# Backbone layer on eight cores: own tiles ahead of halo tiles, q and k projected from scaled x with the shift added as a bias

### What is the reference?

```python
mx = silu(c) @ w_mod + b_mod                 # sh1, sc1, gt1, sh2, sc2, gt2: 6 x 2048
hx = rmsnorm(x, norm1_g) * (1 + sc1) + sh1
q, k, v, g, lf, lb, cb, cc, cx = split(hx @ w_in)     # 512, 512, 1024, 1024, 16, 16, 3 x 1024
la_f = log_sigmoid(lf @ w_gate_f + b_gate_f) / 16     # la_b likewise
o = gla_bidir(q / sqrt(128), k, v, la_f, la_b, s_f, s_b)   # recurrences in both directions
mix = concat(rmsnorm(o) * gla_g * silu(g), cb * conv3(cc * cx))
x = x + gt1 * (mix @ w_out)
h2 = rmsnorm(x, norm2_g) * (1 + sc2) + sh2
x = x + gt2 * ((silu(h2 @ w_ffn_gate) * (h2 @ w_ffn_up)) @ w_ffn_down)
return rmsnorm(x, final_g)
```

### What does the change do?

The eight modulation jobs are reordered: three scale slabs (4, 5, 6), the q slab, the last scale slab (7), the k slab, three shift slabs (0, 1, 2), the first v slab, the last shift slab (3), the second v slab. The own tiles are normalised first and transposed to `hxT`; `xa` is `hxT` times the scale, and q and k are projected from `xa`. The shift's share of q and k is a product of the shift columns with the q and k slabs (`bias_of`), which is added as a per-row bias when q and k are copied from float32 to bf16. Some groups are split into 12 and 4 matmuls. A fourth slab buffer, in the place of the tile buffers `xt`, holds the q slab. The halo tiles are normalised in the second v slab's projection and projected after it. The 16 recurrence units run between the groups of the g slabs, where ScalarE also applies Silu to each group's result; the backward chain and the forward one run in the convolution slabs. The first three convolution channels' results go to a side buffer and are moved by a DMA.

```diff
-FIRST = [4, 0, 5, 1, 6, 2, 7, 3]
+PLACE = [0, 1, 2, 3, 0, 1, 2, 0, 2, 0, 2]
 NEAR = [3, 4, 2, 5, 1, 6, 0, 7]
+HELD = 6
...
-    for n in FIRST:
+    for n in (4, 5, 6):
         mod(n)
+    jobs.append(("q", 0, win[0], KC, 512))
+    mod(7)
+    jobs.append(("k", 0, win[1], KC, 512))
+    for n in (0, 1, 2):
+        mod(n)
+    jobs.append(("v", 0, win[2], KC, 512))
+    mod(3)
+    jobs.append(("v", 1, win[3], KC, 512))
+    behind = {("halo", 1): 16, ("halo", 2): 17, ("g", 0): 18, ("g", 1): 19, ("conv", 0): 12, ("conv", 2): 13, ("conv", 4): 14, ("conv", 5): 15,
+              ("conv", 7): 8, ("outproj", 0): 9, ("outproj", 1): 10, ("outproj", 2): 11}
+
+    def slab(kind, n, src, cols):
+        jobs.append((kind, n, src, KC, cols))
+        if (kind, n) in behind:
+            mod(behind[kind, n])
+
     for n in range(3):
-        jobs.append(("halo", n, win[1 + n], KC, 512))
-        mod(16 + n)
-    jobs.append(("q", 0, win[0], KC, 512))
-    mod(19)
-    jobs.append(("k", 0, win[1], KC, 512))
-    mod(12)
-    for kind, c0, mods in (("v", 2, (13, 14)), ("g", 4, (15, 8))):
-        for s in range(2):
-            jobs.append((kind, s, win[c0 + s], KC, 512))
-            mod(mods[s])
+        slab("halo", n, win[1 + n], 512)
+    for n in range(2):
+        slab("g", n, win[4 + n], 512)
     for ch in range(8):
-        jobs.append(("conv", ch, t["w_conv"][ch], KC, 384))
-        if ch < 3:
-            mod(9 + ch)
+        slab("conv", ch, t["w_conv"][ch], 384)
     for n in range(4):
-        jobs.append(("outproj", n, t["w_out"][n], KC, 512))
+        slab("outproj", n, t["w_out"][n], 512)
...
+    if kind == "v" and n == 1:
+        for t in range(NT):
+            steps.append(("group", t))
+            steps.append(("norm", NT + t))
+            if t >= 1:
+                steps.append(("turn", NT + t - 1))
+            if t == 5:
+                steps.append(("shift", 0))
+        steps += [("low", (0, 0)), ("low", (0, 1)), ("turn", 2 * NT - 1), ("shift", 1)]
     if kind == "halo":
         for j in range(NH):
             g = n * NH + j
             steps.append(("group", j))
-            if g % 2 == 0 and g // 2 < NT:
-                steps.append(("norm", NH + g // 2))
-            if g % 2 == 1 and 0 <= (g - 3) // 2 < NT:
-                steps.append(("turn", NH + (g - 3) // 2))
-            if g in (10, 18):
-                steps.append(("shift", (g - 10) // 8))
+            if g in (4, 5):
+                steps.append(("low", (1, g - 4)))
             if 9 <= g <= 16:
                 steps.append(("far", g - 9))
             if 8 <= g <= 15:
                 steps.append(("gate", g - 8))
-            if g == 22:
+            if g == 21:
                 steps.append(("state", "f"))
-    if kind in ("v", "g"):
-        for t in range(NT):
-            i = n * NT + t + (16 if kind == "g" else 0)
-            steps.append(("group", t))
+    if kind in ("g", "conv"):
+        for j in range(NT if kind == "g" else 6):
+            i = n * NT + j if kind == "g" else 16 + n * 6 + j
+            steps.append(("group", j))
+            if i == 0:
+                steps.append(("state", "b"))
             for part, lag in (("scores", 2), ("sums", 1), ("gate", 0)):
                 if 0 <= i - lag < 16:
-                    steps.append((part, *UNITS[i - lag]))
-            if kind == "g" and 18 <= i <= 30 and i % 2 == 0:
-                steps.append(("chain", NT - 1 - (i - 18) // 2))
-    if kind == "conv":
-        for j in range(6):
-            i = n * 6 + j
-            steps.append(("group", j))
-            if i >= 4 and i % 4 == 0 and i // 4 <= NT:
-                steps.append(("out", i // 4 - 1))
-            if i >= 1 and i % 4 == 1 and i // 4 < NT:
-                steps.append(("forward", i // 4))
+                    steps.append((part, UNITS[i - lag]))
+            if 17 <= i < 16 + NT:
+                steps.append(("chain", NT - 1 - (i - 17)))
+            if i >= 27 and (i - 27) % 4 == 0 and (i - 27) // 4 < NT:
+                steps.append(("out", (i - 27) // 4))
+            if i >= 24 and i % 4 == 0 and (i - 24) // 4 < NT:
+                steps.append(("forward", (i - 24) // 4))
     return steps
...
+def first_steps(n):
+
+    return {4: [("norm", 0), ("norm", 1), ("turn", 0), ("norm", 2), ("turn", 1)],
+            5: [("norm", 3), ("turn", 2), ("norm", 4), ("turn", 3), ("norm", 5), ("turn", 4)],
+            6: [("norm", 6), ("turn", 5), ("norm", 7), ("turn", 6), ("turn", 7)]}[n]
 
 
...
+            def q_part(j, ks):
+                slab, c, half = slab_of(job("q", 0))[0], j // 2, j % 2
+                if ks[0] == 0:
+                    bank("q", 0, j)
+                some(("q", 0, j), lambda k: slab[:, k, c * 128:(c + 1) * 128], lambda k: xa[:, k, half * 512:(half + 1) * 512], ks)
+
+            def v_part(t, ks):
+                slab = slab_of(job("v", 0))[0]
+                if ks[0] == 0:
+                    bank("v", 0, t)
+                some(("v", 0, t), lambda k: hxT[:, k, t * 128:(t + 1) * 128], lambda k: slab[:, k, :], ks)
+
+            def bias_of(kind):
+
+                i = job(kind, 0)
+                pe.wait_ge(V.sem, V.at("shT"))
+                mod("b" + kind, slab_of(i)[0], shT)
+                P.known[("job", i)] = P.n
+
+            def mod(n, slab, of):
                 ps = bank("mod", n)
                 for i in range(4):
                     for j in range(4):
-                        ins = pe.matmul(ps[32 * j:32 * j + 32, :], lhsT=scT[:, 4 * i + j, :], rhs=slab[:, 4 * i + j, :], start=(i == 0), stop=(i == 3))
+                        ins = pe.matmul(ps[32 * j:32 * j + 32, :], lhsT=of[:, 4 * i + j, :], rhs=slab[:, 4 * i + j, :], start=(i == 0), stop=(i == 3))
                 ins.then_inc(P.sem, P.tick("mod", n))
 
...
+                if kind == "mod" and n in (4, 5, 6):
+                    if n == 4:
+                        pe.wait_ge(ident_in, 16)
+                    for what, x in first_steps(n):
+                        if what == "turn":
                             transposes(("x", x), xn[x % 2], None, None)
-                        if n == FIRST[0]:
-                            pe.wait_ge(small2, 16 * 6)
-                        mod_columns(n)
-                elif kind == "halo":
+                    early_mod(n)
+                    if n == 4:
+                        pe.wait_ge(small2, 16 * 6)
+                    mod_columns(n)
+                elif kind == "q":
+                    landed(i)
+                    own_ready("xa", 2)
+                    for j in range(4):
+                        q_part(j, range(12))
+                elif kind == "mod" and n == 7:
+                    early_mod(n)
+                    for j in range(4, HELD):
+                        q_part(j, range(12))
+                    mod_columns(n)
+                    own_ready("xa", 3)
+                    for j in range(HELD):
+                        q_part(j, range(12, KC))
+                    for j in range(HELD, 8):
+                        q_part(j, range(KC))
+                elif kind == "k":
+                    landed(i)
+                    for j in range(8):
+                        c, half = j // 2, j % 2
+                        ps = bank(kind, n, j)
+                        sixteen(ps[:], (kind, n, j), lambda k: slab[:, k, c * 128:(c + 1) * 128], lambda k: xa[:, k, half * 512:(half + 1) * 512])
+                        if j in (2, 5):
+                            early_mod(j // 3)
+                        if j in (3, 6):
+                            mod_columns(j // 3 - 1)
+                elif kind == "mod" and n in (0, 1):
+                    continue
+                elif kind == "mod" and n == 2:
+                    early_mod(n)
+                    mod_columns(n)
+                elif kind == "v" and n == 0:
+                    landed(i)
+                    own_ready("hx", 2)
+                    for t in range(4):
+                        v_part(t, range(12))
+                elif kind == "mod" and n == 3:
+                    early_mod(n)
+                    for t in range(4, HELD):
+                        v_part(t, range(12))
+                    mod_columns(n)
+                    own_ready("hx", 3)
+                    for t in range(4):
+                        v_part(t, range(12, KC))
+                    bias_of("q")
+                    bias_of("k")
+                    for t in range(4, HELD):
+                        v_part(t, range(12, KC))
+                    mod_columns("bq")
+                    v_part(6, range(KC))
+                    mod_columns("bk")
+                    v_part(7, range(KC))
+                    P.known[("job", job("v", 0))] = P.n
+                elif kind == "mod":
+                    landed(i)
+                    mod(n, slab, scT)
+                    P.known[("job", i)] = P.n
+                elif kind == "v":
+                    landed(i)
                     for what, at in walk(kind, n):
```

(213 more changed lines are left out.)

290 lines of the change are left out of this document (129 added, 161 removed).

### What did one profiled run look like?

How to read it: one execution, slowest core, us unless ns; L and a number is a source line. 1 busy time by engine, 2 the same in 40 slices (tenths; PEclk the granted TensorE clock), 3 DMA queues, 4 the chain that set the end, 5 groups by cost and what they waited for, 6 DMA issues and landing times.

```text
span 1744.9 us, 21549 instructions; the slowest of 8 cores (1738.5 to 1744.9 us)
## 1 busy us (share of the span) xinstructions
PE 1614.1 (93%) x8194; PEld 770.7 (44%) x8194; DVE 483.0 (28%) x835; ACT 347.2 (20%) x692; POOL 277.2 (16%) x251
## 2 busy tenths in 40 slices
PE   0447999999999999998999999999999999999996
PEld 0323444455445444444444444444444444444442
DVE  0331431176245542235111221110220011220047
ACT  1242551155232311224001000001001000000124
POOL 1000000000000001342000252000351000540046
PEclk9999999999999999999999999999999999999998
DMA  9999975765878678453697345534354342465423
GB/s 169 217 194 203 219 126 97 129 109 96 151 122 145 111 174 170 79 97 74 106 146 126 70 85 97 87 59 73 69 91 82 73 85 36 73 105 89 80 85 150
DMA packets 51000, 198.29 MB, mean 114 GB/s; under 512 B 3420, under 2 KB 3796, under 8 KB 47444
## 3 DMA queue, kind: packets, MB, share of 16 engines
q0 software_dynamic: 43568, 159.59, 54.8%
q1 hardware_dynamic: 7332, 37.33, 6.3%
HBM read 348.10 MB, written 8.39 MB: 204 GB/s over the span
## 4 chain that ended last, share of the span: by engine, by line
PE 86%; DMA 9%; DVE 2%; issue 1%; ACT 1%; POOL 0%; SPq 0%; POOLq 0%; DVEq 0%; ACTq 0%
PE psf L378 61%; PE psf L640 14%; DMA slab<-w_mod 4%; PE psf L630 3%; DMA slab<-w_in 2%; DMA glagb<-gla_norm_g 2%; PE psf L610 2%; PE psf L385 1%; PE psf L372 1%; PE psf L453 1%; PE psf L395 1%; PE psf L404 0%; PE psf L392 0%; PE psf L411 0%; PE psf L438 0%
## 5 line engine op out<-in xcount | busy, mean ns | idle before, releaser
L378 PE MATMUL psf<-h2T,slab 128*128 128x512 bf16 x2688 | 582.0, 379 | 0.0
L378 PEld LDWEIGHTS psf<-h2T,slab 128*128 128x128 bf16 x2688 | 262.7, 98 | 319.2 <-issue 4.0
L1260 POOL TENSOR_TENSOR xres<-xres,etmp 128x512 f32<-128x512 f32 x160 | 212.9, 1336 | 241.8 <-DVE etmp L1100 241.8
L640 PE MATMUL psf<-slab,hT 128*128 128x512 bf16 x1152 | 249.1, 379 | 0.0
L378 PE MATMUL psf<-hxT,slab 128*128 128x512 bf16 x1024 | 225.2, 379 | 0.0
L881 ACT ACTIVATE sgate<-psf 128x512 bf16<-128x512 f32 x88 | 52.5, 597 | 779.9 <-PE psf L378 761.2
L1234 DVE TENSOR_TENSOR hT<-psf,sgate 128x512 bf16<-128x512 f32 x88 | 60.8, 691 | 481.3 <-PE psf L378 481.3
L1100 DVE TENSOR_TENSOR etmp<-psf,bc 128x512 f32<-128x512 f32 x160 | 110.0, 691 | 276.9 <-PE psf L640 174.0
L640 PEld LDWEIGHTS psf<-slab,hT 128*128 128x128 bf16 x1152 | 112.7, 98 | 135.9
L378 PEld LDWEIGHTS psf<-hxT,slab 128*128 128x128 bf16 x1024 | 99.4, 98 | 119.3 <-issue 4.3
L378 PE MATMUL psf<-slab,hxT 128*128 128x512 bf16 x512 | 115.1, 379 | 0.0
(11 more groups left out here) (182 smaller groups left out, 1008.5 us busy)
## 6 DMA issues: line engine op xcount, KB each, us to landing
slab<-w_mod POOLq DMA_DIRECT2D x24, 2048.0 KB, 18.1
slab<-w_ffn_gate POOLq DMA_DIRECT2D x11, 2048.0 KB, 15.4
slab<-w_ffn_up POOLq DMA_DIRECT2D x11, 2048.0 KB, 15.4
slab<-w_in POOLq DMA_DIRECT2D x9, 2048.0 KB, 27.9
slab<-w_ffn_down POOLq DMA_DIRECT2D x12, 1536.0 KB, 12.1
xt<-xs SPq DMA_DIRECT2D x16, 1024.0 KB, 12.0
slab<-w_conv POOLq DMA_DIRECT2D x8, 1536.0 KB, 21.1
xres<-xs SPq DMA_DIRECT2D x8, 1024.0 KB, 12.3
```

Source lines behind the costliest of these rows:

```text
L378: ins = pe.matmul(ps, lhsT=lhs(k), rhs=rhs(k), start=(k == 0), stop=(k == KC - 1))
L640: ins = pe.matmul(ps[:], lhsT=hT[:, c, t * 128:(t + 1) * 128], rhs=slab[:, c, :], start=(c == 0), stop=(c == nk - 1))
L1260: pool.tensor_tensor(out=x, in0=x, in1=etmp[added[0] % 2][:], op=ALU.add).then_inc(G.sem, G.tick("res", added[0]))
```

### What were the times without the change?

| what | value |
|---|---|
| time, median of 3 runs | 1747.06 us (1747.05 to 1748.49) |
| the profiled execution: its time, span of its slowest core | 1746.56 us, 1744.9 us |
| TensorE busy | 1614.1 us, 93% |
| VectorE, ScalarE, GpSimd busy | 483.0, 347.2, 277.2 us |
| TensorE busy tenths, first 6 of 40 slices of 43.6 us | 0 4 4 7 9 9 |
| DMA busy tenths, the same slices | 9 9 9 9 9 7 |
| DMA, GB/s, the same slices | 169 217 194 203 219 126 |
| own or halo tile (xt), 1 MB: from issue to landing, median | 12.0 us |
| granted TensorE clock, by slice | 9 tenths or more, up to the last slice |

### Did it help?

Change in run time: +2.5%.

| what | before | after |
|---|---|---|
| time, median | 1747.78 us | 1793.22 us |
| ratio of after to before, 95% interval | | 1.0254 (1.024 to 1.0268) |
| profiled execution: its time, span of its slowest core | 1746.56, 1744.9 us | 1791.21, 1789.7 us |

Both kernels were timed again side by side, which is why the figure before differs a little from the one above. The medians hold one disturbed run each (1875.44 and 1944.62 us); the ratio leaves them out. The change costs 2.5%, about 45 us, four times what I had forecast, and beyond the range.

What follows compares the result with a forecast made beforehand. The prediction took DMA to set the pace in the opening and ScalarE's step, with its table loads, to exceed TensorE's in the g slabs. Sum: 1747 - 1 + 11 + 1, about 1758 us, range 1736 to 1777.

Steps and rivals of the forecast that it cites:

- the opening 1 us better: Opening, up to the end of the second v slab: a net gain of about 1 us, the bias products' 8 us included.
- the g slabs 11 us worse: g slabs: sixteen steps, each 0.7 us longer on ScalarE than on TensorE, lose 11 us.
- the convolution slabs 1 us worse: Convolution slabs: being denser, they cost perhaps 1 us more in waits.
- one mechanism: g slabs: Silu and Exp alternate on ScalarE, each switch a table load of 1.28 us; loss 11 us.
- the failed step: Opening: second v slab ends near 277 us, with work done that the old kernel would finish near 278 us.
- The 8 us that I had charged for the products' work: Opening: the bias products (shift with q and k slabs) cost 8 us, counted within the net gain of about 1 us.
- ScalarE's step: g slabs: six operations of 0.6 us and two table loads, 6.2 us, 6.4 with gaps.
- TensorE's step: g slabs: 3.5 us plus 1.1 for a unit's sums and as much again for smaller products, 5.7 us.
- The strongest way to the other side: Opening and g slabs: q near 95 us, halo tiles hidden, g stage loses 5 us: 1738 us; chance of faster 0.30.

### Why was the forecast right in direction and wrong in size?

The forecast was 1758 us: the opening 1 us better, the g slabs 11 us worse, the convolution slabs 1 us worse. The kernel took 1793 us, where the one before took 1748. Direction and one mechanism were right; the size was not.

**Main cause of the measured outcome.** Three separate losses, each shown by taking it away alone: table switches in the g slabs (20 us), slabs held for the shift's product in the opening (18.5 us with the product left out too, 17 of them by the holding alone), and the first slab of the output projection landing late (9 us). With all three taken away the kernel took 1747.9 us, ratio 1.0002 to the one before. That kernel leaves out the product and Silu, so it flatters the change; even so the denser opening, which is what the change buys, shows no measurable gain, and the side effects are the 45 us.

**The opening: the failed step.** I said that the second v slab's stage ends near 277 us, and that this equals what the old kernel has done by 278 us. It ended at 293 (its low-rank products at 292.7). Up to 223 us it came nearly as I had worked it out (q from 105 us forecast, 107 measured; q and k done at 175, measured 175.6; first v slab done at 223, forecast and measured). What I left unpriced is when the second v slab lands. Its buffer is the k slab's, which stays held until the last of the shift slabs has been turned into columns and the product is issued, at 213 us. The load then shares the queues with two halo tiles and another slab and lands at 235, so TensorE does nothing for 12.7 us of the 16. I also let the chain of halo tiles start when their first load is issued; but ScalarE takes its instructions in order, the first group's copy stands ahead of the first halo tile's square, and that copy waited for the late slab until 241 us. From the slab's landing to the halo projections it took 58 us, where I had 54 for the whole stage. Of these 4 us, 3.7 are slower matmuls: after its waits of 12.7 and 6.8 us TensorE took 9.02 us for 32 matmuls and 5.37 for 16, where without a wait before them 32 took 7.07 us and 16 took 3.62. With the product left out and the slabs released when q and k are done, the time was 1773.5 us; with the product left out and the slabs still held, 1792.9 us. These two kernels differ in nothing but the holding. The 8 us that I had charged for the products' work were thus not a cost of that size: the trace has 1.9 us of TensorE for the products and as much for turning them into columns, and they hid in a wait. The price was the holding.

**The g slabs: mechanism right, term too small.** I put ScalarE's step at 6.4 us against 5.7 us for TensorE, 0.7 us times 16. Measured from one unit's sums to the next: mostly 6.24 us, as the six operations and two table loads of 1.28 us add up to, and 99.1 us from the first unit's sums to the last's; with Silu replaced by a copy, so that no table is switched, 5.27 us and 83.5 us. The mis-sized term is TensorE's step: I added busy times of groups that overlap, and an estimate of 1.1 us for the smaller products. The old stage of units, 83.4 us with a step of 5.27, was in the trace and would have given it at once. The difference, 15.6 us, is what the switches cost in the stage; 20 us was what the whole kernel gained without them.

On the price of a switch, the Trainium skill (ScalarE: Activation LUTs, What ACT_TABLE_LOAD costs) gives about 1283 ns for the load and about 1380 ns of drain, 2.66 us in all. The load's 1283 ns is this trace's. The drain isn't seen here: one load starts 0.9 us after an operation of 0.63 us has begun, the next operation starts 0.02 us after the load's end, and the whole step is 6.24 us, which leaves room for the load alone.

**The output projection: not foreseen.** I allowed 1 us for everything behind the g slabs. The new list of jobs puts a modulation slab between the last convolution slab and the first of the output projection; with three buffers in turn, the load of that first slab can only be issued when the seventh convolution slab is done, 20 us ahead of its use, at a moment when the eight x tiles of the residual, now asked for later than before, fill the queues. The load took some 30 us to land; TensorE waited 9.6 us, and its first eight matmuls then took 3.57 us instead of 1.89. The order alone, with that slab behind the fourth convolution slab, gave back 9 us.

**The strongest way to the other side**, 1738 us, supposed that q starts near 95 us, that the halo tiles hide wholly and that the g stage loses only 5 us. None of it came: q started at 107 us, TensorE waited for halo tiles (6.8 us at the longest), and the g stage lost 15.6 us. With the product and the holding removed the halo projections still start only at 275.5 us, 2.5 us ahead of the 278 at which I had put the old kernel's same work; no faster opening was hidden there.

### What carries over to other kernels?

When a change uses a loaded buffer a second time, look up which load has been waiting for that buffer, and price its landing with what else is in the queues at that moment; the second use's own work can cost nothing while the holding costs everything. Moving work between stages changes its neighbours on every engine: ask which function tables alternate there, and take a stage's pace from the time between like instructions in the old trace, not from a sum of busy times. In a list of loads with few buffers, one more slab ahead of a stage shortens the lead of that stage's first load.

### What did the runs show of the hardware?

A 1 MB tile that lands in 5.7 us (median) while few slabs move takes 11.9 us with slabs in flight, so that earlier slabs made the kernel 14 us slower. After the wait of 9.6 us before the output projection the granted TensorE clock was 0.73 over the next 10 us, and eight matmuls took 3.57 us against 1.89 us in the kernel that didn't wait: the wait cost about 2.5 us on top of itself, taking the next eight (2.67 against 1.89 us) along. Before the change the output projection began after a wait of 1.2 us at a clock of 1.00. The window is this:

```profile
719.00:729.00 10.00, 9.56 (x32) 3.82 (x33) 1.38 (x2) 0.00 (x0) 0.85 (x1) 0.73 1.03 258
```

The 0.73 behind the busy times is the mean granted clock. It lies between the two levels that the clock has, 1.2 and 2.4 GHz (0.5 and 1.0): it was at the lower one for part of the stretch. Where the memory queues set the pace, the lower level cost nothing that shows: in the kernel before, one core had a granted clock of 0.50 from 60 to 147 us and another 1.00, and their spans were 1743.7 and 1744.9 us.
